# Attention turns moved between products, and a rearranged first pair of weight blocks, in a two-layer encoder kernel

**Trace summary.** The page is one execution under the profiler, slowest core; times in us unless marked ns, Lnnn a source line. Parts: engine busy times, 40 slices in busy tenths (PEclk is TensorE's granted clock), DMA queues, the critical chain, the costliest instruction groups (busy, mean ns, idle before and its releaser), DMA issues. The chain is left out here.

```text
span 1723.8 us, 26126 instructions
## 1 busy us (share of the span) xinstructions
PE 1634.1 (95%) x8288; PEld 1370.9 (80%) x8288; DVE 1245.2 (72%) x2049; ACT 886.7 (51%) x1919; POOL 736.0 (43%) x571
## 2 busy tenths in 40 slices
PE   3899999999999999999999989899999999999995
PEld 2788888887888888888888878699876888888884
DVE  4687686686685785876866852244997988888998
ACT  4446445454363363464454552133217777777775
POOL 5442343333332433433434333021217777777772
PEclk8999999999999999999999999999998999999998
DMA  4111111111111111111111251111101000000002
GB/s 152 38 51 52 52 62 49 43 61 49 55 61 37 49 61 57 50 52 48 61 49 44 76 202 47 39 56 48 44 1 43 7 27 27 27 27 27 6 7 116
DMA packets 39720, 88.76 MB, mean 51 GB/s; under 512 B 4592, under 2 KB 4720, under 8 KB 39408
## 3 DMA queue, kind: packets, MB, share of 16 engines
q1 hardware_dynamic: 39664, 88.04, 14.8%
HBM read 80.16 MB, written 7.86 MB: 51 GB/s over the span
## 5 line engine op out<-in xcount | busy, mean ns | idle before, releaser
L1083 PE MATMUL bankA<-hT_t,w_high 128*128 128x512 f32 x1280 | 402.7, 396 | 2.1 <-issue 2.1
L532 POOL TENSOR_TENSOR w_low<-w_low_raw,w_high 128x512 fp32r<-128x512 f32 x120 | 163.9, 1379 | 440.9 <-ACT w_high L624 440.9
L1083 PE MATMUL bankA<-hT_b,w_high 128*128 128x512 f32 x960 | 306.2, 400 | 14.8 <-DVE w_low L798 8.0
L1083 PEld LDWEIGHTS bankA<-hT_t,w_high 128*128 128x128 f32 x1280 | 233.6, 188 | 47.4 <-issue 2.3
L1083 PE MATMUL bankA<-hT_t,w_low 128*128 128x512 f32 x640 | 249.7, 390 | 0.0
L1083 PEld LDWEIGHTS bankA<-hT_b,w_high 128*128 128x128 f32 x960 | 176.6, 191 | 48.7 <-DVE w_low L798 13.1
L852 DVE TENSOR_TENSOR part<-bankA,part 128x512 f32<-128x512 f32 x176 | 120.6, 685 | 119.9 <-PE bankA L1083 118.7
L1083 PE MATMUL bankA<-hT_b,w_low 128*128 128x512 f32 x480 | 189.3, 394 | 0.0
L624 ACT ACTIVATE w_high<-w_low_raw 128x512 fp32r<-128x512 f32 x240 | 144.1, 624 | 79.2 <-PE bankA L1083 45.9
L548 POOL TENSOR_TENSOR qk<-part,qk 128x512 fp32r<-128x512 f32 x72 | 103.4, 1436 | 158.9 <-ACT qk L674 158.9
L1083 PEld LDWEIGHTS bankA<-hT_t,w_low 128*128 128x128 f32 x640 | 120.2, 188 | 25.9
(11 more groups left out here) (258 smaller groups left out, 3824.1 us busy)
## 6 DMA issues: line engine op xcount, KB each, us to landing
w_low_raw<-a_w_in SPq DMA_DIRECT2D x120, 256.0 KB, 2.9
w_late<-a_w_in SPq DMA_DIRECT2D x40, 256.0 KB, 2.6
X<-x_prompt SPq DMA_DIRECT2D x8, 512.0 KB, 6.6
X<-x_sample SPq DMA_DIRECT2D x8, 512.0 KB, 7.7
bias<-alibi SPq DMA_DIRECT2D x8, 512.0 KB, 3.7
gateT<-b_w_gate SPq DMA_DIRECT2D x8, 512.0 KB, 4.0
raw_o<-b_w_out SPq DMA_DIRECT2D x16, 256.0 KB, 2.7
y_heads<-gate SPq DMA_DIRECT2D x14, 256.0 KB, 2.0
```

Of the source, the lines that this page charges most:

```text
L532: pool.tensor_tensor(weight(LO, w), raw(w), weight(HI, w), ALU.subtract).then_inc(w_split[w], 1)
L1083: ins = pe.matmul(ps[:, :], weight(a, w)[:, k * P:(k + 1) * P], tokens(c, o, k), start=(fresh and i == 0), stop=(i == last), skip_group_ch ...
```

**Starting point.**

| what | value |
|---|---|
| median of three runs | 1725.67 us (1725.64 to 1725.93) |
| profiled execution, its own time | 1725.56 us |
| its span | 1723.8 us |
| PE busy | 1634.1 us, 95% |
| DVE, ACT, POOL busy | 1245.2, 886.7, 736.0 us |
| mean granted clock of TensorE | 0.986 |
| PE busy from 0 to 50 us | 21.43 us, granted clock 0.86 |
| PE busy from 110 to 1200 us | 1058.14 of 1090 us, granted clock 1.00 |

**Computes.**

```python
def dilated_mixer(h, w_in, w_out):
    proj = h @ w_in                       # h = rms_norm(x, norm_g[i])
    for g, (window, dil) in enumerate(A_GROUPS):
        q, k, v = (proj[..., base + n * gw: base + (n + 1) * gw].reshape(B, S, A_HEADS, A_HEAD_DIM)
                   for n in range(3))
        o, lse = dilated_window_attention(q, k, v, slopes[g], window, dil)
...
    wts = jax.nn.softmax(jnp.stack(lses), axis=0)
    o = jnp.sum(wts[..., None] * jnp.stack(outs).astype(jnp.float32), axis=0)
    gate = proj[..., -A_BRANCH:]
    y = o.reshape(B, S, A_BRANCH).astype(h.dtype) * jax.nn.silu(gate)
    return y @ w_out
```

**Change tried.** In the lists: for pair 0, "weigh 0 3", "gated 0" and "turn 1 0" stand directly behind the sum c22 after p5, ahead of that pair's take, weight sums and splits (TensorE's own order stays the same); in pair 4, "v_turn 0 0" follows p5 instead of p7; in the tail, groups and parts of the output product are reordered. In the beginning: quarters a21 and a22 are loaded ahead of the second batch's rows; the second batch's rows are scaled one by one between the low parts of the second tokens, after p1's and p2's weights are split; of the token sums, t3 and t4 stay on GpSimd and t2 and t1 go to VectorE, with t1 after the second product's tokens and a semaphore for each engine's sums.

```diff
--- before.py
+++ after.py
@@ -98,7 +98,7 @@
             "p6": [("weigh", 0, 0), ("turn", 0, 1)],
             "p2": [("weigh", 0, 1), ("turn", 0, 2)],
             "p7": [("weigh", 0, 2), ("turn", 0, 3)],
-            "p5": [("weigh", 0, 3), ("turn", 1, 0)],
+            "p5": [],
             "p4": [("weigh", 1, 0), ("turn", 1, 1)],
             "p3": [("weigh", 1, 1), ("turn", 1, 2), ("score", "s0", 0)]},
         1: {"p1": [("weigh", 1, 2), ("turn", 1, 3), ("score", "s0", 1), ("max", 0, 0)],
@@ -125,8 +125,8 @@
         4: {"p1": [("gate", 1), ("weights", 0)],
             "p6": [("gate", 0), ("v_turn", 2, 1), ("weights", 1)],
             "p2": [],
-            "p7": [("v_turn", 0, 0)],
-            "p5": [],
+            "p7": [],
+            "p5": [("v_turn", 0, 0)],
             "p4": [("v_turn", 1, 1)],
             "p3": [("v_turn", 1, 0)]},
     }
@@ -135,13 +135,14 @@
 
 def pair_steps(r, order):
     w, extra = r + 1, beside(r)
+    beside_sum = [("weigh", 0, 3), ("gated", 0), ("turn", 1, 0)]
     split = [("hi", r, "s3"), ("lo", r, "s3"), ("lo", r, "s1"), ("load", w, "a11"), ("load", w, "a22")]
     own = {
         "p1": [("snap", r)] + ([] if r == 0 and order is PRODUCTS else split),
         "p6": [("sum", r, "u2"), ("lo", r, "a22"), ("load", w, "a21")],
         "p2": [("c11", r), ("load", w, "a12"), ("hi", w, "a11")],
         "p7": [("sum", r, "u3"), ("mix", w, "s3"), ("hi", r, "s4"), ("lo", r, "s4")],
-        "p5": [("sum", r, "c22")] + [("gated", 0)] * (r == 0) + [("take", r, "c22"), ("mix", w, "s1"), ("mix", w, "s2"), ("hi", w, "a12"),
+        "p5": [("sum", r, "c22")] + beside_sum * (r == 0) + [("take", r, "c22"), ("mix", w, "s1"), ("mix", w, "s2"), ("hi", w, "a12"),
                ("hi", w, "s1"), ("hi", w, "s2"), ("lo", w, "a11")],
         "p4": [("sum", r, "c21"), ("take", r, "c21"), ("hi", w, "a22")],
         "p3": [("sum", r, "c12"), ("mix", w, "s4"), ("lo", w, "s2"), ("lo", w, "a12"), ("take", r, "c12")],
@@ -154,28 +155,27 @@
     return out
 
 
...
+def turn_tokens(n):
+    return [("turn_tokens", n, k) for k in range(KH)]
+
+
+
+FIRST_PAIR = turn_tokens(0) + [("hi", 0, "a12"), ("lo", 0, "a12"), ("product", 0, "p1")]
+for k_first in range(KH):
+    FIRST_PAIR += [("scale", k_first), ("turn_tokens", 1, k_first)]
+FIRST_PAIR += [("snap", 0), ("hi", 0, "s2"), ("lo", 0, "s2"), ("hi", 0, "s3"), ("lo", 0, "s3"), ("hi", 0, "s1"),
+               ("hi", 0, "a22"), ("rows", "t2"), ("load", 1, "a11"), ("product", 0, "p2")]
+FIRST_PAIR += turn_tokens(2) + [("rows", "t4"), ("rows", "t1"), ("load", 1, "a12"), ("hi", 1, "a11"), ("product", 0, "p6")]
+FIRST_PAIR += turn_tokens(3) + [("sum", 0, "u2"), ("lo", 0, "s1"), ("lo", 0, "a22"), ("load", 1, "a21"), ("load", 1, "a22"),
+                                ("product", 0, "p7")]
+FIRST_PAIR += turn_tokens(4) + [("sum", 0, "u3"), ("mix", 1, "s3"), ("hi", 0, "s4"), ("lo", 0, "s4"), ("product", 0, "p5")]
+FIRST_PAIR += turn_tokens(5) + [("sum", 0, "c22"), ("c11", 0), ("take", 0, "c22"), ("mix", 1, "s1"), ("mix", 1, "s2"),
+                                ("hi", 1, "a12"), ("hi", 1, "s1"), ("hi", 1, "s2"), ("lo", 1, "a11"), ("product", 0, "p4")]
+FIRST_PAIR += turn_tokens(6) + [("sum", 0, "c21"), ("take", 0, "c21"), ("hi", 1, "a22"), ("product", 0, "p3"),
+                                ("sum", 0, "c12"), ("mix", 1, "s4"), ("lo", 1, "s2"), ("lo", 1, "a12"), ("take", 0, "c12"),
+                                ("score", "s0", 0)]
...
 FIVE = range(5)
 TAIL = [("late",), ("turn", 0, 0), ("fetch", 6), ("part", 0, 0), ("weigh", 0, 0), ("turn", 0, 1), ("group", 2),
-        ("part", 1, 0), ("weigh", 0, 1), ("turn", 0, 2), ("part", 2, 0), ("group", 3), ("weigh", 0, 2), ("turn", 0, 3),
-        ("part", 3, 0), ("weigh", 0, 3), ("gated", 0), ("turn", 1, 0), ("own", 0), ("part", 4, 0), ("part", 0, 1),
-        ("weigh", 1, 0), ("turn", 1, 1), ("group", 4), ("part", 1, 1), ("weigh", 1, 1), ("turn", 1, 2), ("part", 2, 1),
-        ("weigh", 1, 2), ("turn", 1, 3), ("part", 3, 1), ("group", 5), ("weigh", 1, 3), ("gated", 1), ("own", 1),
-        ("part", 4, 1), ("group", 7), ("group", 6)]
+        ("part", 1, 0), ("weigh", 0, 1), ("turn", 0, 2), ("part", 2, 0), ("weigh", 0, 2), ("turn", 0, 3), ("group", 3),
+        ("part", 3, 0), ("weigh", 0, 3), ("gated", 0), ("turn", 1, 0), ("own", 0), ("part", 4, 0),
+        ("weigh", 1, 0), ("turn", 1, 1), ("group", 4), ("part", 0, 1), ("weigh", 1, 1), ("turn", 1, 2), ("part", 1, 1),
+        ("weigh", 1, 2), ("turn", 1, 3), ("part", 2, 1), ("group", 5), ("weigh", 1, 3), ("gated", 1), ("own", 1),
+        ("part", 3, 1), ("part", 4, 1), ("group", 7), ("group", 6)]
 TAIL += [("part", t, 2) for t in FIVE]
 for t_tail in range(2 * NT):
     if t_tail > 4:
...
@@ -486,10 +490,11 @@
 
             load(0, 0, "a11")
             sp.dma_start(g_row, io["norm_g"][0].partition_broadcast(P)).then_inc(g_loaded, 16)
+            for q in ("a21", "a22"):
+                load(0, 0, q)
             for i in range(QT, NT):
                 load_rows(sp, io, X, x_loaded, i)
-            for q in ("a21", "a22", "a12"):
-                load(0, 0, q)
+            load(0, 0, "a12")
             sp.wait_ge(rows_scaled, 12)
             load_bias(0)
             body(0, FIRST_HEAD)
@@ -549,7 +554,12 @@
 
             def body(h, steps):
                 for s in steps:
-                    if s[0] == "lo" and s[2] not in BY_VECTOR:
+                    if s == ("rows", "t4"):
+                        for j in range(QT):
+                            pool.wait_ge(row_sum, j + 1)
+                            pool.tensor_tensor(row_sums[:, 3, j, :], rows(1, 0, j), row_sums[:, 0, j, :],
+                                               ALU.subtract).then_inc(row_diff, 1)
+                    elif s[0] == "lo" and s[2] not in BY_VECTOR:
                         split(h, s[1], s[2])
                     elif s[0] == "take" and s[1] < 3:
                         take(h, s[1], s[2])
@@ -565,28 +575,9 @@
...
             for j in range(QT):
                 pool.wait_ge(rows_scaled, 2 * QT + j + 1)
...
+                pool.tensor_tensor(row_sums[:, 1, j, :], rows(1, 1, j), rows(0, 1, j), ALU.subtract).then_inc(row_diff, 1)
...
@@ -646,7 +636,8 @@
                 ps = x_ps[:, :]
                 if r < 3:
                     if is_first(h) and r == 0:
-                        act.wait_ge(row_sum, 4 * QT)
+                        act.wait_ge(row_sum, 2 * QT)
+                        act.wait_ge(row_diff, 2 * QT)
                     free_scores(h, r, 1)
                     dst = qk[HI][:, 0, 0, :]
                     if r == 0:
...
+            def sum_rows(o, j):
+                if o == "t2":
+                    dve.wait_ge(row_diff, j + 1)
+                    dve.tensor_tensor(row_sums[:, 0, j, :], row_sums[:, 1, j, :], rows(0, 0, j), ALU.add).then_inc(row_sum, 1)
+                else:
+                    dve.tensor_tensor(row_sums[:, 2, j, :], rows(0, 1, j), rows(0, 0, j), ALU.subtract).then_inc(row_sum, 1)
 
             def chain(ins, h, name):
                 ins.then_inc(chained, 1)
@@ -952,10 +946,15 @@
             def body(h, steps):
                 for s in steps:
                     if s[0] == "turn_tokens":
-                        turn_tokens(s[1])
-                    elif s[0] == "split_first":
-                        for w in ("s2", "a12"):
-                            split(0, 0, w)
+                        turn_tokens(s[1], s[2])
+                    elif s[0] == "scale":
+                        if s[1] == 0:
+                            rate(1)
+                            dve.wait_ge(rstd_ready, 2)
+                        scale(QT + s[1], slice(0, D))
+                    elif s[0] == "rows" and s[1] != "t4":
+                        for j in range(QT):
+                            sum_rows(s[1], j)
                     elif s[0] == "mix":
                         mix(h, s[1], s[2])
                     elif s[0] == "group" and s[1] in GROUPS_BY[1]:
@@ -1015,12 +1014,7 @@
                 for i in range(QT):
                     scale(i, slice(half * HALF, (half + 1) * HALF))
             split(0, 0, "a11")
-            turn_tokens(0)
-            rate(1)
-            dve.wait_ge(rstd_ready, 2)
-            for i in range(QT, NT):
-                scale(i, slice(0, D))
-            body(0, FIRST_HEAD[1:])
+            body(0, FIRST_HEAD)
             with dve.Fori(1, A_HEADS - 1) as h:
                 body(h, HEAD)
             body(A_HEADS - 1, LAST_HEAD)
@@ -1038,7 +1032,7 @@
                 elif o == "b22":
                     pe.wait_ge(rows_scaled, 3 * QT)
                 else:
-                    pe.wait_ge(row_sum, {"t2": 2 * QT, "t3": 2 * QT, "t1": 3 * QT, "t4": 4 * QT}[o])
+                    pe.wait_ge(row_sum if o in ("t2", "t1") else row_diff, QT if o in ("t2", "t3") else 2 * QT)
                 if at >= 4:
                     pe.wait_ge(turn_taken, at - 3)
                 for j in range(QT):
...
```

(26 more changed lines are left out.)

**Estimate beforehand.** TensorE was taken to bound the kernel where the change acts; 9.5 + 9.5 + 1.2 + 1 = 21 us of removed waits gave 1704.5 us, range 1699 to 1714.

**After the run.** Change in run time: -0.83%.

The changed kernel takes 1711.32 us (median of four runs, 1709.72 to 1712.29) against 1725.66 us: a ratio of 0.9917, 95% interval 0.9900 to 0.9934, so 14.3 us faster. The time lies in the predicted range and 6.8 us above the predicted 1704.5 us. The profiled execution took 1712.29 us, its span is 1710.5 us; the span of before was 1723.8 us.

What follows compares the result with a forecast made beforehand.

Steps and rivals of the forecast that it cites:

- the turn of the first probabilities: Batch 1's first transposed probabilities, low part moved ahead on VectorE: 11.6 us of weighing waits over seven heads, 9.5 us net.
- the value turn: Value turn waiting for ScalarE's copy of vT, eight times 1.2 us: one product later removes it all, 9.5 us.
- the tail: The tail's two TensorE waits of 2.4 us: half counted as gained, 1.2 us.
- the beginning: First pair, where TensorE waits for GpSimd's row sums until 40.43: sums some 2.5 us earlier, 1 us net gain.
- the 0.3 us: Given back per head at the next weighing, which TensorE reaches 1.7 us sooner while its operand comes no sooner.
- Its first half: In the beginning, row sums come at about 38, some 2.5 us earlier, at an estimated 0.86 us a VectorE sum.
- The second half: In the beginning, four more sums ahead of the next low parts and the combination take most back, leaving 1 us.
- The strongest other side: VectorE's first-pair chain ends 7 us later and heads' next weighings wait again, giving back 21 us: 1732 us; slower 0.05.

**Why the direction and range were right, and where the sum failed.**

The main cause of the 14.3 us is two moves in the shared list of steps: one takes a wait of 1.2 us of TensorE out of each of eight heads, the other about halves a wait of 1.7 us in seven. With the two moves alone the kernel took 1708.7 us, 16.6 us less than the 1725.3 us of before. The new beginning alone costs 2.4 us (1727.7 us; the interval is 0.7 to 4.0 us) and the new tail alone is worth nothing (1725.6 us). 16.6 - 2.4 - 0.3 = 13.9 us agrees with the 14.3 us measured for the whole.

The forecast was 9.5 us for the turn of the first probabilities, 9.5 us for the value turn, 1.2 us for the tail and 1 us for the beginning, 21 us in all. The mechanism of the two moves was right and the range was wide enough, but three of the four terms were too high: the turn by 3.1 us, the tail by 1.5 us, the beginning by 3.4 us and with the wrong sign.

- **The value turn** was forecast to give the whole wait back, 9.5 us, because TensorE has a further product between the copy of vT and its use. Right: with this move alone the kernel took 1715.2 us, 10.2 us less, all eight waits of 1.2 us vanished from the trace, and the wait of the weighing products stayed at 1.7 us.
- **The turn of the first probabilities**, moved ahead of two weight sums and a split on VectorE, was forecast to give its wait of 11.6 us less 0.3 us a head, 9.5 us. Added to the value turn it took a further 6.4 us (1715.2 to 1708.7 us), and the wait only fell from 11.6 to 6.3 us. The step that failed is the 0.3 us. In the trace of before, VectorE finished the operand of the next weighing at 310.05 us (309.36 + 0.69) and TensorE came to it at 311.11 us, a slack of 1.06 us. In the changed kernel TensorE runs from p4 to that weighing without its stop of 1.69 us, while the operand's chain (sum c21, ScalarE's take, a weight split, the copy of the turn, the low part) starts no earlier (6.36 us behind the same group of matmuls, 6.25 us before). The slack is used up and 0.89 us of wait remains in that head. Read as such, the trace of before gave the sum: 1.69 - 1.06 = 0.63 us a head, still short of 0.89 us, but twice my figure. What remains is again a matter of place: TensorE finishes that operand's transposition at 304.25 us, and ScalarE copies it only at 306.53 us, behind the take of c21 and a weight split. Moving this turn too was not tried.
- **The tail** was forecast at 1.2 us. Wrong: its waits are 2.4 us before and after, and the reordering alone measured a ratio of 1.0003 (0.9994 to 1.0013). In the changed kernel's trace the low parts that end these waits (at 1000.06 and 1015.04 us) still stand on VectorE right behind the 2.29 us split of a group (997.85 and 1012.83 us), which the new order left where it was.
- **The beginning** was forecast at 1 us net gain: row sums ready 2.5 us sooner, most of it taken back later. Its first half was wrong. VectorE's sums ended TensorE's wait at 41.6 us instead of 40.4 us, because the four sums that it took over first (t2) took 1.42 us each on average and not the 0.86 us that I had estimated from the scalings, and because the low part ahead of them took 1.37 us instead of 0.69 us. With GpSimd merely held back until those sums were done, they took 0.62 us each, TensorE's wait ended at 38.6 us, as I had forecast for the change itself, and the kernel with the new beginning went from 1727.7 to 1726.1 us. So the sums were shared between two engines that slow each other on this work. The second half was right in kind, but small: with the t1 sums and four low parts ahead of the combination, the fourth product waits 2.3 us instead of 2.1 us.
- **Why the early weight quarters did not help**: they let GpSimd form weight sums while VectorE scaled rows, and the eight scalings went from 5.4 to 9.4 us. With the old load order the scalings took 5.4 us again, but VectorE then waited for GpSimd's weight sums until 21.1 us; the first product started at 22.5 us against 22.2 us, and the time stayed (1727.2 against 1727.7 us).
- **The strongest other side**, 1732 us, was that VectorE falls 7 us behind in the first pair and the moved waits come back in full. It did not come: TensorE's long wait ended 1.1 us later, and of the two waits the one of 1.69 us came back at 0.89 us, the one of 1.2 us not at all.

How VectorE and GpSimd meet agrees with the Trainium skill, "SBUF — State Buffer", section "SBUF: two separate sides", which says that the two engines share a pair of SBUF ports as an exclusive lock when VectorE reads two SBUF inputs and GpSimd reads SBUF too. The trace bears it out in the main: the scalings took 9.44 - 5.39 = 4.05 us more, while GpSimd ran four weight sums, about 5.0 us of work at the 1.26 us that one takes alone.

The beginning's cost arises ahead of the fourth product. TensorE's long wait ends at 40.4 to 40.9 us in four traces with the old beginning, and at 41.6 to 42.1 us in three with the new sums as they are in the change. From the fourth product to the first transposition of vT seven of the eight traces take the same 76.45 to 76.50 us, with the old beginning and the new; in the eighth, of the run that held GpSimd back, the granted clock was 0.83 from 50 to 60 us and the stretch took 77.92 us. So the score product's wait of 1.4 us, which lies in that stretch, is no part of the cost. It stands in the four traces whose granted clock was 1.00 from 70 to 110 us, one of them with the old beginning, and not in the four whose clock was 0.96 there, one of them with the new. Not settled is how the 2.4 us divide among the parts of the beginning; holding GpSimd back recovered 1.7 us, and its interval overlaps that of the new beginning alone.

**What to carry to other kernels.**

Where engines walk one shared list of steps, a wait of the busiest engine on a step that stands behind unrelated work can be removed by moving that step alone; its worth is no more than the slack of the next operand on the way (1.06 us here, for a wait of 1.69 us), so read that slack from the trace (operand ready against operand used) before summing. Before splitting elementwise work with two SBUF operands between VectorE and GpSimd, price it at the durations that the trace shows with both engines busy: here 1.42 us beside GpSimd against 0.62 us alone.

**What the runs showed of the hardware that was not expected.**

VectorE's operations that read one operand from PSUM were not slowed by GpSimd: the token low parts take 0.69 us also while GpSimd forms the t4 sums (38.66 to 43.65 us in the run that held GpSimd back), while VectorE's sums of two SBUF tiles took 1.42 us beside GpSimd and 0.62 us without it.

The same stretch of identical work varies by a microsecond with the granted clock. From the end of TensorE's wait to the fourth product the kernel before takes 53.88 - 40.43 = 13.45 us and the kernel with the new tail alone, whose beginning is the same, 52.90 - 40.57 = 12.33 us. The windows from 40 to 50 us (columns: the window and its length, busy time and count of PE, PEld, DVE, ACT and POOL, then the granted clock, the DMA share and GB/s), of before and then of that kernel:

```profile
40.00:50.00 10.00, 9.57 (x42) 8.06 (x43) 3.46 (x5) 3.92 (x7) 10.00 (x9) 0.68 0.00 0
```

```profile
40.00:50.00 10.00, 9.43 (x48) 8.04 (x49) 4.15 (x6) 4.35 (x8) 10.00 (x9) 0.79 0.00 0
```

Behind the long wait the matmuls run at the lower of the two levels (1.2 GHz; 0.63 us each in the trace of before, 0.39 us later at 2.4 GHz), and the clock rose sooner in one execution than in the other. Single profiles that differ by 1 us behind that wait therefore prove nothing by themselves; the medians above were needed.
